# Score products of two key heads on the two row halves of the TensorE array, a ring of 16 exponential tiles, rewritten order tables, and moved loads at the seams of a two-layer fused kernel

## The chip, the cores and the metric

The program runs on the eight cores of one Trainium2 chip. Each core takes one sample of the batch (4096 latent tokens and 256 context tokens, 1024 wide) through both layers, and the cores exchange nothing. The time of a run is the device time of its slowest core, in microseconds. All instructions are placed by hand: each engine (TensorE or PE, VectorE or DVE, ScalarE or ACT, GpSimd or POOL, and SyncE or SP, which issues most of the transfers) runs its own list in order, and semaphores tie the lists together.

## The reference, cut to what matters

```python
# layer 0: h = rms_norm(x)*(1+scale)+shift;  x = x + gate * mixer_ab(h)
z = h @ w_in; u, v, g_a, x_b, g_b = split(z)          # mixer_ab, 5 blocks of 512
y_a = u * (spatial mix of layer_norm(v)) * silu(g_a)  # per chunk of 128 tokens
y_b = real(fft2(x_b over tokens and 128 channels)) * silu(g_b)
y = concat([y_a, y_b]) @ w_out
# layer 1: 16 query heads, 4 key heads, head size 64
q, k, v, g = split_c(h @ w_in_c); q, k = rope_2d(q), rope_2d(k)
s_ctx = einsum('bqkgd,bjkd->bkgqj', qb, k_ctx) * 64**-0.5   # 256 context keys
s_win = einsum('bqkgd,bjkd->bkgqj', qb, kb) * 64**-0.5      # keys within +-128, masked
p = sink_softmax(concat([s_ctx, s_win]), sink)
o = einsum('bkgqj,bjkd->bqkgd', p, vals)
x = x + gate * ((o * silu(g)) @ w_out_c)
return rms_norm(x, final_g)
```

The scores contract over a head size of 64, half of the 128 rows of the array.

## The kernel before, in words

**The opening.** SP loads the modulation weights `ada_w` in eight tiles for layer 0 (`awst`), the first four token tiles `xt`, small vectors and four more of each. PE forms the modulation (`ada`, line 467), turns it into columns (`modT_of`, line 476, four groups of four column blocks), transposes the first normed tokens (`turn`, line 515), and DVE writes them as `hT` (line 987). POOL loads the five blocks of `win` with a converting transfer (line 1292); the first is released by the landing of modulation tile 6.

**Stage 1** (`steps_1`) walks 8 groups of 512 tokens through `w_in`, with the context's work, the modulation of layer 1 and the scaling of the output weights (`wo`, `wt`) strewn in as "extra" steps. The five blocks of layer 1's projection weights, `winc`, are loaded by POOL as steps `wc` (line 1316), one after every second `wt` and the last at the end. The branch x_b goes to a scratch tensor in HBM and comes back as `XR` (eight transfers, SP line 1419).

**Stage 2** (`steps_2`) is the Fourier mixing: `S1` (line 680), `M2` (line 684), `S2` (lines 689 to 692), for four channel groups g. `S1` is the one place of the kernel in which matmuls use 64 of the 128 array rows: two passes of 64 columns, one on rows 0 to 63 and one on rows 64 to 127, write two different PSUM banks, eight times over. Around it stand `M2`, whole-array passes of 128 columns, and `dkv` (line 656) and `dkT` (line 664), which project and transpose the context's keys. DVE multiplies S2's result into `syb` (line 1149), and SP stores `syb` to `yT_scratch`. POOL zeroes a border of `TT` (line 1326) once stage 1's stores have landed. In the SP list, the loads of `yTg` (line 1476) and of the first four residual tiles `x1t` (line 1478) stand behind the store of `syb[2]` and a wait for its landing (`syl`, 2).

**Stage 3** is layer 1 together with layer 0's output product, in rounds of one 128-token tile each. What each engine does in a round is a table of words (`PE_ROUND`, `ACT_ROUND`, `DVE_ROUND`): a word names a step, its sub-block and the tile it works on relative to the round. `op` is layer 0's output product (line 718), `turn` the transposes of the normed tile (726), `q0 q1 kv g0 g1` the five blocks of layer 1's input product (737), `qT` and `kT` transposes of the rotated queries and keys (746, 754), `QK` the scores (766), `PV` the products with the values (784), `ogT` transposes (794), `out` the output product (802). Of `QK21-2` the 2 is the key head, the 1 the key block, and -2 the tile. A score takes one of three PSUM banks (`SC`); ACT turns it into `PT` by exp (line 925), DVE masks two of the three window blocks (1216). The products of 512 columns take turns on three banks (`Z`), which DVE empties, and transposes and PV on two (`X`). For the scores each key head has a 128-row stationary tile of which one half is zero: `krd`, `kTd` and `kcT` hold four heads of [64 data, 64 zero] rows, so that one 128-row pass picks its head out of a pair of query heads in `qT`.

```python
PT = [b.t("PT%d" % i, [128, 512], BF16) for i in range(12)]                # L316
lhs = kcT[:, kh, idx, :] if kind == "c" else kTd[:, kh, idx, :]            # L764
e.matmul(out=P.f[z][:], lhsT=lhs, rhs=qT[t % 3][:, c4:c4 + 4, :], ...)     # L766
```

## Time and profile before

| | us |
|---|---|
| median of 3 runs | 1485.12 |
| lowest and highest | 1339.72, 1500.61 |
| the profiled execution, device time | 1338.15 |
| its span on the slowest core | 1336.6 |
| spans of the eight cores | 1318.2 to 1336.6 |
| PE busy | 1218.7 (91%) |
| DVE, ACT, POOL busy | 802.0, 656.2, 429.3 (60%, 49%, 32%) |

The span runs from the first to the last instruction of a core; a busy time adds up the instructions of an engine, overlaps counted once. PE's instructions are pipelined: a matmul of 512 columns is shown with about 380 ns, but the next one begins some 216 ns after it, so a chain of work tells more than a busy time. The profiled execution belongs to the lower of the times shown, and everything below is reckoned against it.

### The profile page before, as it was taken

The numbers are of one execution on the slowest core, as the hardware profiler recorded it, in microseconds if no ns is written. First come the engines' busy times: TensorE is split into PE (matmuls) and PEld (weight loads), VectorE is DVE, ScalarE is ACT, GpSimd is POOL, SyncE is SP. The second block draws the span as 40 slices with busy tenths as digits, with TensorE's granted clock in tenths as the row PEclk, the third lists the DMA queues.
The fourth block names the chain that finished last, engine by engine and source line by source line (L and its number), as shares of the span: only waits on it lengthen the run. The fifth ranks groups of instructions, "written<-read, shape, count | busy, mean of one in ns | idle before, by whom it ended". The sixth has DMA issues, their size and how long they took to land.

```text
span 1336.6 us, 31144 instructions; the slowest of 8 cores (1318.2 to 1336.6 us)
## 1 busy us (share of the span) xinstructions
PE 1218.7 (91%) x9644; PEld 643.7 (48%) x9644; DVE 802.0 (60%) x1641; ACT 656.2 (49%) x1144; POOL 429.3 (32%) x569
## 2 busy tenths in 40 slices
PE   2788999989998966899999999999999999999985
PEld 0434445434444455445555555555555555555542
DVE  0334356644344345567777777777777777677763
ACT  1123132222122153267666676666766766667673
POOL 0124155322135410333343333333433334333321
PEclk9999999989899978899999999999999999999997
DMA  8978042375635955211021121211202102112001
GB/s 260 253 167 250 24 163 90 99 242 168 231 82 129 212 182 195 116 49 48 33 80 49 49 65 49 73 40 49 81 33 66 63 33 80 49 45 69 18 33 49
DMA packets 56453, 135.74 MB, mean 102 GB/s; under 512 B 5475, under 2 KB 34915, under 8 KB 50278
## 3 DMA queue, kind: packets, MB, share of 16 engines
q1 hardware_dynamic: 54278, 122.17, 28.1%
q0 software_dynamic: 2016, 11.57, 5.0%
q8 instruction: 85, 1.39, 0.4%
q14 instruction: 74, 0.61, 0.2%
HBM read 111.87 MB, written 33.42 MB: 109 GB/s over the span
## 4 chain that ended last, share of the span: by engine, by line
PE 78%; DMA 9%; issue 4%; DVE 3%; POOL 2%; SPq 2%; ACT 1%; DVEq 0%; POOLq 0%; ACTq 0%
PE p L737 21%; PE p L766 10%; PE p L502 9%; PE p L802 8%; PE p L718 8%; PE p L784 6%; PE p L494 4%; DMA xb_scratch<-s_xbo 2%; DMA s_XR<-xb_scratch 2%; DMA s_awst<-ada_w 2%; PE p L467 1%; PE p L726 1%; PE p L794 1%; DMA s_awstl<-ada_w 1%; PE p L746 1%
## 5 line engine op out<-in xcount | busy, mean ns | idle before, releaser
L925 ACT ACTIVATE s_PT<-p 128x512 bf16<-128x512 f32 x632 | 356.6, 601 | 195.0 <-PE p L766 184.3
L737 PE MATMUL p<-s_winc,s_hTl 128*128 128x512 bf16 x1280 | 296.4, 379 | 0.0
L1365 POOL TENSOR_TENSOR s_og<-s_on,s_sgl 128x256 bf16<-128x256 f32 x128 | 94.2, 736 | 355.5 <-DVE s_on L1232 355.5
L737 PEld LDWEIGHTS p<-s_winc,s_hTl 128*128 128x128 bf16 x1280 | 125.3, 98 | 147.6 <-issue 0.8
L502 PE MATMUL p<-s_hT,s_win 128*128 128x512 bf16 x768 | 179.9, 384 | 4.9 <-DMA s_win<-w_in_ab 4.9
L1216 DVE TENSOR_TENSOR s_PT<-s_PT,s_maskb 128x512 bf16<-128x512 bf16 x248 | 126.4, 521 | 29.4 <-ACT s_PT L925 28.6
L494 PE MATMUL p<-s_win,s_hT 128*128 128x512 bf16 x512 | 123.2, 392 | 17.1 <-DVE s_hT L987 10.5
L718 PE MATMUL p<-s_wout,s_yTg 128*128 128x512 bf16 x504 | 122.0, 385 | 9.2 <-DMA s_yTg<-yT_scratch 9.2
L766 PE MATMUL p<-s_qT,s_kTd 128*128 128x512 bf16 x376 | 128.0, 380 | 2.0 <-ACT s_PT L925 0.9
L802 PE MATMUL p<-s_wo,s_ogT 128*128 128x512 bf16 x512 | 122.5, 383 | 1.5 <-ACT s_ogT L932 1.5
L502 PEld LDWEIGHTS p<-s_hT,s_win 128*128 128x128 bf16 x768 | 74.5, 99 | 94.4 <-issue 14.9
L1357 POOL TENSOR_TENSOR s_qr<-s_ra,s_rb 128x512 bf16<-128x512 f32 x64 | 81.3, 1271 | 73.7 <-DVE s_rb L1198 73.7
L784 PE MATMUL p<-s_Vc,s_PT 128*128 128x65 bf16 x1024 | 87.1, 194 | 9.2 <-issue 3.5
L784 PEld LDWEIGHTS p<-s_Vc,s_PT 128*128 128x128 bf16 x1024 | 72.3, 98 | 46.6 <-issue 24.5
L766 PE MATMUL p<-s_qT,s_kcT 128*128 128x512 bf16 x256 | 92.3, 382 | 2.0 <-ACT s_PT L925 1.6
L784 PE MATMUL p<-s_Vp,s_PT 128*128 128x65 bf16 x1504 | 90.5, 193 | 0.0
L494 PEld LDWEIGHTS p<-s_win,s_hT 128*128 128x128 bf16 x512 | 50.0, 100 | 80.0 <-issue 27.6
L1275 POOL TENSOR_TENSOR s_ya<-s_svt,s_usg 128x512 bf16<-128x512 f32 x32 | 41.1, 1291 | 137.3 <-DVE s_svt L1069 129.2
L784 PEld LDWEIGHTS p<-s_Vp,s_PT 128*128 128x128 bf16 x1504 | 78.4, 98 | 0.0
L802 PEld LDWEIGHTS p<-s_wo,s_ogT 128*128 128x128 bf16 x512 | 50.5, 99 | 56.6 <-issue 4.9
L718 PEld LDWEIGHTS p<-s_wout,s_yTg 128*128 128x128 bf16 x504 | 47.7, 99 | 59.3 <-issue 12.1
L827 ACT CAST s_xbo<-p 128x512 bf16<-128x512 f32 x32 | 18.7, 585 | 108.3 <-PE p L494 88.1
(175 smaller groups left out, 1846.1 us busy)
## 6 DMA issues: line engine op xcount, KB each, us to landing
s_xt<-x SPq DMA_DIRECT2D x32, 512.0 KB, 9.1
s_x1t<-x SPq DMA_DIRECT2D x32, 512.0 KB, 3.6
out<-s_x1t SPq DMA_DIRECT2D x32, 512.0 KB, 2.7
s_awst<-ada_w SPq DMA_DIRECT2D x12, 1024.0 KB, 12.8
s_awstl<-ada_w SPq DMA_DIRECT2D x12, 1024.0 KB, 6.8
s_yTg<-yT_scratch SPq DMA_DIRECT2D x14, 512.0 KB, 4.8
s_win<-w_in_ab POOLq DMA_DIRECT2D x5, 1024.0 KB, 12.7
s_winc<-w_in_c POOLq DMA_DIRECT2D x5, 1024.0 KB, 10.8
```

What stands on the lines that cost most here:

```text
L494: i = e.matmul(out=P.f[z][:], lhsT=h[:, k, h0:h0 + 128], rhs=w[:, blk, k, :], start=k == 0, stop=k == 7)
L502: i = e.matmul(out=P.f[z][:, 0:nt], lhsT=win[:, blk, k, c * 128:(c + 1) * 128], rhs=h[:, k, :], start=k == 0, stop=k == 7)
L718: i = e.matmul(out=P.f[z][:], lhsT=lhs, rhs=wout[:, kk, k[1] * 512:(k[1] + 1) * 512], start=kk == 0, stop=kk == 7)
L737: i = e.matmul(out=P.f[z][:], lhsT=hT1[k % 2][:, kk, :], rhs=winc[:, blk, kk, :], start=kk == 0, stop=kk == 7)
L766: e.matmul(out=P.f[z][:], lhsT=lhs, rhs=qT[t % 3][:, c4:c4 + 4, :], start=True, stop=True).then_inc(P.full[z], 1)
L784: i = e.matmul(out=P.f[z][:, hl * 65:(hl + 1) * 65], lhsT=place(t, kh, bi)[0][:, hl * 128:(hl + 1) * 128], rhs=v_, start=bi == bl[0][0], s ...
L802: i = e.matmul(out=P.f[z][:], lhsT=ogT[t % 2][:, kk, :], rhs=wo1[:, kk, k[1] * 512:(k[1] + 1) * 512], start=kk == 0, stop=kk == 7)
L925: e.activation(out=pt[:], in_=P.f[z][:], func=AF.Exp, scale=0.125).then_inc(P.free[z], 1)
L1216: e.tensor_tensor(out=ap(pt, 0, [[128, 4], [1, 128]]), in0=ap(pt, 0, [[128, 4], [1, 128]]), in1=ap(maskb, key_block(k[0], k[2])[2] * 128, ...
L1275: e.tensor_tensor(out=ya[i % 3][:], in0=svt[svt_of[w, k] % 2][:], in1=usg[h % 2][:], op=ALU.mult).then_inc(*C.done("ym", (w, k)))
L1357: e.tensor_tensor(out=o_, in0=ap(t1[r % 2], 0, dims), in1=ap(t2[r % 2], 0, dims), op=ALU.add).then_inc(*C.done("rope", (w, k)))
L1365: e.tensor_tensor(out=og[t % 2][:, kh * 256:(kh + 1) * 256], in0=on_t[kh % 2][:], in1=sg1[t % 3][:, kh * 256:(kh + 1) * 256], op=ALU.mult) ...
```

## The change

- **Scores in pairs.** `QK` on PE becomes `QP`: one step issues two matmuls of 512 columns, of key head `pair` on array rows 0 to 63 and of `pair + 2` on rows 64 to 127, into two neighbouring banks. The zero halves go: `krd`, `kTd` and `kcT` hold two pairs instead of four heads, `kT` and `dkT` have two transposes instead of four, and POOL no longer zeroes `krd`.
- **Banks and ring.** Scores have four banks instead of three, the 512-column products two instead of three. `PT` is a ring of 16 (before 12), with the heads in the order 0, 2, 1, 3.
- **Tables.** All rounds are rewritten. A round of PE now holds 10 QP in five groups of two.
- **Seams.** In the opening, `modT` of each quarter follows its two modulation tiles, the first two `turn` steps stand ahead of the last tile, and the first `win` load is released by tile 5 instead of 6. The `wc` loads stand ahead of `wt` 0 to 3, one each. The border of `TT` no longer waits for the stores. The x1t loads follow the reload of `syb[0]`; the first `yTg` load follows the store of `syb[1]`; for tiles 0 and 1 `op` reads block 6 from `syb[2]` in SBUF, as block 7 from `syb[0]` before; `cosT`, `sinT` and the final gain stand behind.

```diff
-    PE_ROUND = ("out0-4 QK21-2 QK02-2 PV3-3 op1+1 kT-1 QK12-2 QK01-2 q0+0 q1+0 QK04-2 QK13-2 QK14-2 kv+0 QK03-2 "
...
+    PE_ROUND = ("QP10-3 QP00-2 g0-1 PV1-3 kT-1 op0+1 QP02-2 QP03-2 turn+0 out1-4 PV3-3 QP04-2 QP01-2 q0+0 q1+0 "
+               "ogT-3 qT-1 kv+0 PV2-2 QP12-2 QP13-2 PV0-2 op1+1 QP14-2 QP11-2 out0-3 g1+0")
...
+    DVE_ROUND = ("g1-1 xn+0 PV1-3 g0-1 kT-1 op0+1 turn+0 QK02-2 out1-4 PV3-3 QK22-2 QK24-2 q0+0 fin-4 QK04-2 q1+0 "
+               "kv+0 QK12-2 PV0-2 QK32-2 op1+1 QK14-2 PV2-2 out0-3 QK34-2")
...
-            extra += [("wt", k)] + ([("wlt", k + 2)] if k < 6 else []) + ([("wc", k // 2)] if k < 8 and k % 2 == 0 else []) + [("", 0)] * 3
-            extra += [("wc", 4)] if k == 7 else []
+            extra += ([("wc", k)] if k < 4 else []) + [("wt", k)] + ([("wlt", k + 2)] if k < 6 else []) + [("", 0)] * 2
+        extra += [("wc", 4)] + [("", 0)] * 8
...
-        i = 20 * t + 5 * kh + bi
-        return PT[i % 12], divmod((i - 12) // 5, 4) if i >= 12 else None
+        i = 20 * t + 5 * (0, 2, 1, 3)[kh] + bi
+        before = (i - 16) // 20, (0, 2, 1, 3)[(i - 16) // 5 % 4]
+        return PT[i % 16], before if i >= 16 else None
...
             ada(0, cb)
+            if cb == 2:
+                e.wait_ge(*C.at("sel", 0))
+            if cb in (2, 4, 6):
+                modT_of(0, cb // 2 - 1, mod0)
...
-        Z, SC, X = (0, 1, 2), (3, 4, 5), (6, 7)
+        Z, SC, X = (0, 1), (2, 3, 4, 5), (6, 7)
...
+            elif w == "QP":
+                _, pair, bi = k
                 kind, idx, mk = key_block(t, bi)
...
+                zn = [P.take(("s", t, kh, bi), SC[(n_s + kh // 2) % 4]) for kh in (pair, pair + 2)]
+                n_s += 2
+                for z, n in zn:
+                    wait(P.free[z], n)
+                for (z, n), r_ in zip(zn, (slice(0, 64), slice(64, 128))):
+                    lhs = kcT[r_, pair, idx, :] if kind == "c" else kTd[r_, pair, idx, :]
+                    e.matmul(out=P.f[z][:], lhsT=lhs, rhs=qT[t % 3][r_, 4 * pair:4 * pair + 4, :], start=True, stop=True
+                             ).then_inc(P.full[z], 1)
...
         e.wait_ge(*P.emptied(("mix", 7, 3)))
-        e.wait_ge(*C.at("sts", 31))
-        e.wait_ge(*C.at("stx", 31))
         e.wait_ge(*C.at("ym", ("mix", (7, 3))))
-        for j in range(29, 32):
-            e.wait_ge(*C.at("sty", j))
...
                 e.dma_start(out=syb[0][:], in_=d_sgb.ap()[:, 3, :]).then_inc(*C.landed("sgl", 3, 0))
+                for i in range(4):
+                    e.wait_ge(*P.filled(("M2", 1, i)))
+                for k in range(4):
+                    e.dma_start(out=x1t[k][:], in_=d_x.ap()[k * 128:(k + 1) * 128, :]).then_inc(*C.landed("xl", ("r", k), k))
...
+                e.dma_start(out=yTg[0][:, 0:6, :], in_=d_yT.ap()[:, 0:6, 0:256]).then_inc(*C.landed("yl", 0, 0))
```

The PE list in the middle of stage 3, before: the end of one round and the first products of the next, with the scores (L766, one 128-row pass each) strewn singly and in threes between output products (L718), key transposes (L754) and input products (L737).

```order
L718 MATMUL p<-s_wout,s_yTg_190 128x512 x8
L754 MATMUL p<-s_identB,s_krd_179 128x128 x4
L766 MATMUL p<-s_qT_214,s_kTd 128x512
L766 MATMUL p<-s_qT_214,s_kcT 128x512
L737 MATMUL p<-s_winc,s_hTl_219 128x512 x16
L766 MATMUL p<-s_qT_214,s_kTd 128x512 x3
L737 MATMUL p<-s_winc,s_hTl_219 128x512 x8
L766 MATMUL p<-s_qT_214,s_kTd 128x512
L766 MATMUL p<-s_qT_214,s_kcT 128x512 x2
L737 MATMUL p<-s_winc,s_hTl_219 128x512 x8
L766 MATMUL p<-s_qT_214,s_kcT 128x512
```

The same list of the change, also across a round's end: scores are now L782, the output products L733 and L819, the input products L752.

```order
L733 MATMUL p<-s_wout,s_yTg_193 128x512 x8
L782 MATMUL p<-s_qT_205,s_kTd 128x512 x2
L782 MATMUL p<-s_qT_205,s_kcT 128x512 x2
L819 MATMUL p<-s_wo_67,s_ogT_183 128x512 x8
L752 MATMUL p<-s_winc,s_hTl_207 128x512 x8
L782 MATMUL p<-s_qT_205,s_kcT 128x512 x2
L782 MATMUL p<-s_qT_203,s_kcT 128x512 x2
L752 MATMUL p<-s_winc,s_hTl_207 128x512 x8
```

Four half-array matmuls stand together each time, two pairs, with one to three whole-array products between the groups.

The SP list at the end of stage 2, before: the transfers behind the store of `syb_73` (g 0).

```order
L1459 DMA yT_scratch<-s_syb_73 128x4096
L1464 DMA s_syb_73<-sgb_scratch 128x4096
L1459 DMA yT_scratch<-s_syb_165 128x4096
L1468 DMA s_maskf<-wmask 128x256
L1469 DMA s_esink<-sink_logit 128x16
L1470 DMA s_fg<-final_g 128x1024
L1459 DMA yT_scratch<-s_syb_166 128x4096
L1476 DMA s_yTg_190<-yT_scratch 128x7x256
L1476 DMA s_yTg_191<-yT_scratch 128x7x256
L1478 DMA s_x1t_186<-x 128x1024
L1478 DMA s_x1t_187<-x 128x1024
```

And in the change.

```order
L1477 DMA yT_scratch<-s_syb_73 128x4096
L1482 DMA s_syb_73<-sgb_scratch 128x4096
L1486 DMA s_x1t_188<-x 128x1024
L1486 DMA s_x1t_189<-x 128x1024
L1486 DMA s_x1t_190<-x 128x1024
L1486 DMA s_x1t_191<-x 128x1024
L1477 DMA yT_scratch<-s_syb_165 128x4096
L1490 DMA s_maskf<-wmask 128x256
L1491 DMA s_esink<-sink_logit 128x16
L1495 DMA s_yTg_192<-yT_scratch 128x6x256
L1477 DMA yT_scratch<-s_syb_166 128x4096
L1497 DMA s_cosT<-rope_cos 128x2048
```

The four x1t loads have moved ahead of two stores of `syb`, and the first `yTg` load ahead of one.

## Rows read from the trace of the kernel before

**Rows 1.** The page, part 1: busy us (share of the span) and instructions

```profile
PE 1218.7 (91%) x9644; PEld 643.7 (48%) x9644; DVE 802.0 (60%) x1641; ACT 656.2 (49%) x1144; POOL 429.3 (32%) x569
```

**Rows 2.** Chain that ended last: start us, us, what; two starts of q0, 22 rounds apart

```profile
714.33 3.45 PE p L737 x16
...
1247.22 3.45 PE p L737 x16
```

**Rows 3.** The same chain, close up, one round

```profile
786.95 3.45 PE p L737 x16
790.40 0.65 PE p L766 x3
...
795.37 0.14 issue
...
796.70 0.45 PE p L794 x8
...
799.09 0.61 PE p L784 x20
```

**Rows 4.** Busy time in that round (columns in the first row)

```profile
core 1: us, PE busy (x) PEld busy (x) DVE busy (x) ACT busy (x) POOL busy (x), PEclk, DMA share, GB/s
786.95:811.11 24.16, 24.02 (x201) 12.93 (x200) 18.03 (x40) 16.42 (x30) 8.60 (x12) 1.00 0.13 44
```

**Rows 5.** Timeline of PE in stage 2: start us, us, engine, line, operation, rows*columns, shape, count

```profile
501.18 0.62 PE L684 MATMUL p<-s_fc,s_GT 128*128 128x128 bf16 x8
501.73 0.41 PE L680 MATMUL p<-s_tab,s_XR 64*128 64x64 bf16 x16
502.07 0.40 PE L664 MATMUL p<-s_identB,s_krd 128*128 128x128 bf16 x4
```

**Rows 6.** Timeline of DVE in that round, pieces of the queue

```profile
789.16 0.68 DVE L1194 TENSOR_TENSOR s_ra<-p,s_cosT 128x512 f32<-128x512 f32 x1
789.76 0.41 DVE L1196 TENSOR_TENSOR s_rb<-p,s_sinT 128x256 f32<-128x256 f32 x1
...
794.51 1.58 DVE L1170 SCALAR_TENSOR_TENSOR s_xnl<-s_x1t,s_ss,s_Arow 128x1024 bf16<-128x1024 f32 x1
...
797.00 0.42 DVE L1232 TENSOR_TENSOR s_on<-p,s_den 128x256 f32<-128x256 f32 x1 [0.17 <-DVE s_den L1226]
```

**Rows 7.** Timeline of DVE at the seam of stages 2 and 3

```profile
522.61 0.80 DVE L1149 TENSOR_TENSOR s_syb<-p,s_syb 128x512 bf16<-128x512 f32 x1
...
536.29 1.29 DVE L1167 TENSOR_TENSOR s_x1t<-p,s_x1t 128x512 f32<-128x512 f32 x2 [12.63 <-DMA s_x1t<-x]
...
542.71 1.23 DVE L1180 TENSOR_TENSOR s_hTl<-p,s_AB 128x1024 bf16<-128x1024 bf16 x1 [1.44 <-PE p L726]
```

**Rows 8.** Chain that ended last, at the same seam

```profile
525.64 10.48 DMA s_x1t<-x
542.53 3.41 PE p L718 x8
545.95 8.79 PE p L737 x40
```

**Rows 9.** Chain that ended last, in the opening

```profile
23.03 20.63 DMA s_awst<-ada_w
...
46.74 6.96 PE p L476 x32
...
60.29 1.90 PE p L494 x8
...
76.59 12.66 DMA s_win<-w_in_ab
89.49 3.19 PE p L502 x8
```

**Rows 10.** Transfers from 0 to 60 us, busy tenths of the engines in 40 slices

```profile
DMA  0397999998998989879999999999999999899999
```

**Rows 11.** Timeline at the end of stage 1: POOL, PE

```profile
444.84 0.64 POOL L1316 DMA_DIRECT2D s_winc<-w_in_c  x1
...
452.89 0.64 POOL L1316 DMA_DIRECT2D s_winc<-w_in_c  x1
...
476.79 0.61 PE L680 MATMUL p<-s_tab,s_XR 64*128 64x64 bf16 x16 [3.48 <-DMA s_XR<-xb_scratch]
...
480.84 0.15 POOL L1326 MEMSET s_TT<- 128x64 bf16 x1 [1.90 <-DMA yT_scratch<-s_ya]
```

**Rows 12.** Timeline of PE near the end

```profile
1305.23 0.38 PE L766 MATMUL p<-s_qT,s_kcT 128*128 128x512 bf16 x1 [0.68 <-ACT s_PT L925]
```

**Rows 13.** Page, part 5: count | busy us, mean ns | idle before, releaser

```profile
L925 ACT ACTIVATE s_PT<-p 128x512 bf16<-128x512 f32 x632 | 356.6, 601 | 195.0 <-PE p L766 184.3
```

**Rows 14.** The `winc` loads, line 1316, from issue to landing

```profile
DMA to landing us min/median/max: 10.1/10.8/13.7
```

**Rows 15.** Transfers from 440 to 485 us

```profile
DMA packets 2777, 9.29 MB, mean 206 GB/s; under 512 B 354, under 2 KB 1762, under 8 KB 1880
```

**Rows 16.** Chain that ended last, around 391 us

```profile
391.26 10.71 DMA xb_scratch<-s_xbo
```

More of the change, by code:

```diff
@@ L416, in rounds @@
                 t = r + ahead
-                if 0 <= t < NT and (name != "QK" or key_block(t, sub[1])):
+                if 0 <= t < NT and (name not in ("QK", "QP") or key_block(t, sub[1])):
                     out.append((name, (t,) + sub if sub else t))
@@ L662, in pe @@
                 e.wait_ge(P.free[z], n)
-                for kh in range(4):
+                for kh in range(2):
                     i_ = e.transpose(out=P.b[z][:, kh * 128:(kh + 1) * 128], in_=ap(krd[g], kh * 128, [[1, 128]]), identity=identB[:])
@@ L716, in pe @@
                 for kk in range(8):
-                    lhs = yTg[t // 2 % 2][:, kk, t % 2 * 128:(t % 2 + 1) * 128] if t >= 4 or kk < 7 else syb[0][:, t * 128:(t + 1) * 128]
+                    if kk == 7 and t < 4 or kk == 6 and t < 2:
+                        lhs = syb[0 if kk == 7 else 2][:, t * 128:(t + 1) * 128]
+                    else:
+                        lhs = yTg[t // 2 % 2][:, kk, t % 2 * 128:(t % 2 + 1) * 128]
                     i = e.matmul(out=P.f[z][:], lhsT=lhs, rhs=wout[:, kk, k[1] * 512:(k[1] + 1) * 512], start=kk == 0, stop=kk == 7)
@@ L752, in pe @@
                 wait(P.free[z], n)
-                for kh in range(4):
+                for kh in range(2):
                     i = e.transpose(out=P.b[z][:, kh * 128:(kh + 1) * 128], in_=ap(krd[k % 2], kh * 128, [[1, 128]]), identity=identB[:])
                 i.then_inc(P.full[z], 1)
-            elif w == "QK":
-                _, kh, bi = k
+            elif w == "QP":
+                _, pair, bi = k
                 kind, idx, mk = key_block(t, bi)
-                z, n = P.take(("s",) + k, SC[n_s % 3])
-                n_s += 1
                 wait(*P.emptied(("qT", t)))
                 wait(*(P.emptied(("dkT", bi, 0)) if kind == "c" else P.emptied(("kT", t + bi - 3))))
-                wait(P.free[z], n)
-                lhs = kcT[:, kh, idx, :] if kind == "c" else kTd[:, kh, idx, :]
-                c4 = 4 * (kh % 2)
-                e.matmul(out=P.f[z][:], lhsT=lhs, rhs=qT[t % 3][:, c4:c4 + 4, :], start=True, stop=True).then_inc(P.full[z], 1)
+                zn = [P.take(("s", t, kh, bi), SC[(n_s + kh // 2) % 4]) for kh in (pair, pair + 2)]
[6 more added lines that the diff above has]
+                             ).then_inc(P.full[z], 1)
             elif w == "PV":
@@ L796, in pe @@
             elif w == "out":
[L797 removed]
+                z, n = P.take(("lo",) + k, Z[n_z % 2])
                 n_z += 1
@@ L881, in act @@
                 e.wait_ge(*P.filled((w, g, i)))
-                e.copy(out=ap(kcT, g * 128, [[256, 4], [1, 128]]), in_=ap(P.b[z], 0, [[128, 4], [1, 128]])).then_inc(P.free[z], 1)
+                e.copy(out=ap(kcT, g * 128, [[256, 2], [1, 128]]), in_=ap(P.b[z], 0, [[128, 2], [1, 128]])).then_inc(P.free[z], 1)
             elif w == "M2":
@@ L1014, in dve @@
             ada(0, cb, mod0[:, cb * 256:(cb + 1) * 256])
-            if cb >= 4:
-                norm(cb - 4)
-        for q in range(4):
-            modT_of(0, q)
-        z, n = P.of("swT")
-        e.wait_ge(*P.filled("swT"))
-        e.tensor_copy(out=ap(swT, 0, [[1, 512]]), in_=P.f[z][:]).then_inc(P.free[z], 1)
+            if 3 <= cb < 7:
+                norm(cb - 3)
+            if cb in (2, 4, 6):
+                modT_of(0, cb // 2 - 1)
+            if cb == 5:
+                z, n = P.of("swT")
+                e.wait_ge(*P.filled("swT"))
+                e.tensor_copy(out=ap(swT, 0, [[1, 512]]), in_=P.f[z][:]).then_inc(P.free[z], 1)
+        modT_of(0, 3)
         n_v = 0
```

108 lines of the change are left out of this document (56 added, 52 removed).

## Prediction

> **What bounds the kernel now.** The page's first part shows PE busy for 1218.7 of 1336.6 us, DVE for 802.0 and ACT for 656.2 [rows 1]. That is an average over stages, so the chain of work that ended last was read next. From about 546 us on it is one PE instruction behind another. It gives the period of stage 3: q0 starts at 714.33 and, 22 rounds on, at 1247.22 [rows 2], so a round is 24.22 us. The close view of one round says what is in it [rows 3]: 16 passes of 512 columns take 3.45 us, which is 0.216 each, and three scores take 0.65, again 0.216 each. A score that uses half of the array's rows costs as much as any other. A PV takes 0.61, eight transposes 0.45. The sum of a round is 9 products of 8 passes (15.5), 20 scores (4.3), four PV (2.4) and 28 transposes (1.6), together 23.9; the other 0.3 of 24.22 is waiting such as the 0.14 of issue ahead of a PV. In the same round DVE is busy 18.03, ACT 16.42, and the granted clock is 1.00, the 2.4 GHz level [rows 4]. So what PE sheds in a round shortens the round, until DVE, the next, is reached.
>
> Outside the rounds the chain goes through transfers in three places. In the opening it waits 20.63 us for `awst` and 12.66 for `win` [rows 9], with the transfer engines close to full all along [rows 10]. At the end of stage 1 PE waits for `XR` until 476.79, while two of the `winc` loads are under way [rows 11]. At the seam of stages 2 and 3, DVE's last product into `syb` starts at 522.61 and its next work at 536.29, after 12.63 us of waiting for x1t [rows 7], which the chain shows as a transfer of 10.48 [rows 8].
>
> **Scores in pairs: does a pair cost one pass?** No score here runs on half of the rows, but S1 of stage 2 does, in the same manner: rows 0 to 63 and 64 to 127 in turn, into two banks. Its 16 passes of 64 columns show 0.41 from the first start to the last end [rows 5]. Four transposes show 0.40 and eight M2 passes 0.62, so a pass adds 0.055 to 0.06 and the last one lasts 0.22 from start to end; S1's 64-column pass, shorter, lasts about 0.19. That leaves 0.22 for 15 starts, 0.015 apart: a pair in 0.029. At 2.4 GHz 64 columns are 0.027. The two halves do run together. I take a pair of 512-column scores as one pass of 0.216. The bound on the other side is no overlap, two passes.
>
> **What a visit to half rows costs.** The same three rows price the change of shape. M2's eighth start is at 501.18 + 7 x 0.057 = 501.58; S1 starts at 501.73, 0.15 later instead of 0.057, so entering costs about 0.10. S1's last start is near 501.95; the transposes start at 502.07, 0.12 later instead of 0.03, so leaving costs about 0.09. A visit costs 0.19. At whole-array work of one shape nothing of the kind shows: products and scores follow without a gap [rows 3]. The order shows five visits of two pairs in a round, so 5 x 0.19 = 0.95. Bounds: 0, if a long product hides the preparation that short passes leave bare, and 0.33 a visit, if each change must wait out the whole tail of a 512-column pass (0.38 shown less 0.216, so 0.165, twice), which is 1.65 a round. I take the measured 0.19, since both its sides are the shapes in question but for the number of columns.
>
> The Trainium skill, TensorEngine Tiling, Key Properties, says that changing the tiling mode, not just the tile, drains the engine; by that rule the upper bound is the one to expect. The 0.10 of the trace agrees with the rule in kind.
>
> **The round.** Ten passes go, 10 x 0.216 = 2.16. Two of four key transposes go, 0.11. The visits add 0.95. Net 1.32, so 24.22 becomes 22.90, with the 0.3 of waiting kept. DVE's 18.03 falls by perhaps 0.1 (half of the `kTd` copy), which is 79% of the new round, or 82% with the hand-offs of 0.17 inside each PV [rows 6]. Does anything wait with two Z banks instead of three? The third product must find the first one's bank emptied. The longest evacuation is q0's on DVE, 0.68 + 0.41 + 0.41, less overlaps 1.3 [rows 6], under the 1.73 of the product between; the risk is a long instruction ahead of it (xn, 1.58, same rows). The tightest place by the tables is out1, which needs g0's bank: g0 waits for ACT's tanh behind g1 and four exponentials (about 0.8 + 4 x 0.6 after the round's start, then 1.4 for tanh and DVE: 4.7), and out1 comes at 0.6 + 1.7 + 0.6 + 0.1 + 1.7 + 0.6 + 0.45 = 5.8. One us is left. Score banks: a group's four exponentials take 2.4 (0.60 each) [rows 13], and the nearest groups start 2.9 apart. So no new wait is priced in. It pays in the rounds that PE bounds, those that score tiles 0 to 29. In the last two PE waits for ACT's exponentials [rows 12], and fewer passes buy nothing. 30 x 1.32 = 39.6 us.
>
> **The seam of stages 2 and 3.** The x1t loads now go out some 20 us ahead, and for tiles 0 and 1 nothing waits for the landing of `syb[2]`. What is late next is the end of S2 itself: DVE ends at 523.4, op(0,0) runs 1.73, and DVE adds both halves from about 525.4 to 527.8, instead of 536.29 to 537.58: 9.8 earlier. From there to the evacuated transposes, at 543.94, the chain took 6.3 us [rows 7] and stays: square, rstd, scaling, transposes, evacuation. The 3.41 of an op at half clock that stood ahead of q0 [rows 8] no longer does. So q0 starts near 534.4 instead of 545.95, 11.5 earlier. That op is run later (1.7), and the first q0 now runs at 1.2 GHz in its place (1.7). Net 8. Bounds: 3, if x1t or the first `yTg` lands late because 2 MB of x share the queue with the reload of `syb[0]`, and 11.5.
>
> **The opening.** Three of the four `modT` groups (6.96 for four) go under the wait for `awst`, and the first transposes too, so `hT` could be ready 6 to 7 us sooner. But what PE waits for at 89.49 is the last `win` block [rows 9], behind transfers that already fill the engines [rows 10]. The first `win` load goes out 3 us sooner. I take 3; bounds 0 and 7.
>
> **The end of stage 1.** One `winc` load of 10 to 14 us [rows 14] leaves the stretch in which XR comes in, which held two. Of 9.3 MB moved there [rows 15] it is about 1. The border of `TT` loses a wait of 1.9 [rows 11]. I take 2 in all; bounds 5 gained and 4 lost, since the other four loads now crowd the stretch from 380 to 420, where a store of xb already took 10.71 [rows 16].
>
> **The sum.** 1336.6 - 39.6 - 8 - 3 - 2 = 1284.0 of span; the device time is 1.55 above the span (1338.15 against 1336.6), so 1285.5, say 1285. The profiled execution stands 0.1% under the lowest run shown and 10% under the median of three (1485.12); the sum is made, and the forecast stated, on the level of the profiled one.
>
> **The rivals.**
> - *Visits cost nothing* (0.12): the round is 21.95, 28.5 us better, 1257. For it: long products could hide what 64- and 128-column passes leave bare. Against: the gap stands between ready instructions.
> - *Visits cost the whole tail* (0.14): 1.65 a round in place of 0.95, 21 us worse, 1306. By the skill's rule on drained modes, above, this is the case; the 0.10 in the trace speaks against so much.
> - *Long halves do not overlap* (0.06): only the transposes are saved and the visits paid, +0.84 a round, +25 with seams of -13: 1350, no change. Against: 0.015 a pass in S1. For: S1's passes are short, and its banks are written for 0.2 us at a time.
> - *Evacuation becomes the bound, slower* (0.05): two Z banks, all of them emptied by DVE. If an evacuation stands behind a 1.58 instruction when its product ends, the fill after next waits up to 1.58 + 1.4 - 1.73 = 1.25; with xn, fin and turn all hitting, 3.7 a round, so 26.6, and 30 x 2.4 - 13 = +59, 1397. It decides from about 2.7 a round on. Against: the walk above finds none, and DVE is idle a fifth of the round. The Trainium skill, TensorEngine Tiling, PSUM Bottleneck, warns that tiling speeds up TensorE and not the emptying of PSUM; a mild form of it, one place of 0.6 a round, would give 1303.
> - *The seams give nothing* (0.03 by itself): 1298.
>
> **How the numbers follow.** The forecast, pairs at one pass and visits near 0.2, with the seams within their bounds, has 0.60, and by itself spans 1270 to 1300. The range takes in the free visits (1257, less some 3 for the seams) and the dear ones with poor seams (1306 + 10): 1254 to 1316. Left out are the two cases above it, 0.11, and the tails of the others. About 2% is what a measurement can tell from no change: 1311. Faster by more: 0.60 + 0.12 + 0.03 and most of the dear visits, 0.08, together 0.83. Within 2%: the halves that do not overlap, 0.06, and the dear visits with poor seams, 0.06, together 0.12. Slower: 0.05.
>
> **What would show it.** Right: scores in twos with starts 0.216 or less apart per pair, 0.1 extra on either side of a group of four, rounds of 22.9, x1t no longer a releaser at the seam, q0 near 530 to 535. Wrong: pairs 0.43 apart; PE waiting for DVE ahead of a product (Z banks) or for ACT ahead of a pair; DVE over 95% busy in a round; stores of xb that hold ACT between 380 and 420.

## The result, and the profile after

The changed kernel takes 1296.12 us (median of 4 runs, 1292.36 to 1299.72). The kernel before, run beside it, has a median of 1413.85 us: 1339.72, 1342.58, 1485.12 and 1500.61. In the last two the cores of a die ran at a lower granted clock, which happens in some executions whatever the kernel, and the comparisons leave such runs out: the ratio is 0.9662, with a 95% interval of 0.9614 to 0.971. That is 3.4% faster.

Profiled, the changed kernel took 1296.76 us with a span of 1295.2; before it was 1338.15 and 1336.6. So 41.4 us of span went. The forecast was 52.6. The page, part 1 and two lines of part 5, beside [rows 1, 13]:

```profile
PE 1182.5 (91%) x9576; PEld 597.7 (46%) x9576; DVE 819.2 (63%) x1641; ACT 634.7 (49%) x1144; POOL 434.9 (34%) x567
...
L946 ACT ACTIVATE s_PT<-p 128x512 bf16<-128x512 f32 x632 | 330.3, 603 | 142.8 <-PE p L782 141.6
...
L1238 DVE TENSOR_TENSOR s_PT<-s_PT,s_maskb 128x512 bf16<-128x512 bf16 x248 | 160.2, 657 | 4.1 <-ACT s_PT L946 3.8
```

The chain of work that ended last, in order of time (start us, us, what), at the first op products and at q0 of tiles 0, 3, 30 and 31:

```profile
525.88 4.95 PE p L733 x16
...
538.23 7.31 PE p L752 x24
...
592.83 3.56 PE p L752 x16
...
1204.38 3.56 PE p L752 x16
...
1226.01 3.56 PE p L752 x16
```

From tile 3 to tile 30 are 27 rounds in 611.55 us, 22.65 each; before it was 24.22 [rows 2]. The same chain within one round, and the busy times of that round, which answer to [rows 3, 4]:

```profile
796.14 0.54 PE p L782 x4
796.68 3.56 PE p L752 x16
...
801.14 1.73 PE p L752 x8
802.86 0.60 PE p L801 x20
803.47 0.54 PE p L782 x4
804.00 0.71 PE p L801 x20
804.72 1.73 PE p L733 x8
806.45 0.54 PE p L782 x4
806.98 1.83 PE p L819 x8
```

```profile
796.68:819.33 22.65, 22.65 (x200) 11.37 (x200) 18.60 (x40) 15.70 (x30) 8.91 (x11) 1.00 0.21 72
```

Line 782 is the pairs. Four half-row scores take 0.54: two passes of 0.216 are 0.43, and 0.11 is the entry. What follows a visit is 0.10 longer than the same work elsewhere: a product of eight passes 1.83 instead of 1.73, a PV 0.71 instead of 0.60, two products 3.56 instead of 3.45. So a pair costs one pass, and a visit 0.21. PE is busy in the whole of the 22.65, and no wait is left.

The span, cut at three marks (the last product into `syb` on DVE, q0 of tile 3, q0 of tile 31), with the forecast's terms put to the stretch they fell in. Its 30 rounds are shared out by where the scores stand: of the 632 score matmuls 26 come ahead of q0 of tile 3 (1.3 rounds), 560 between q0 of tile 3 and q0 of tile 31 (28 rounds), and the rest behind.

| stretch | before | after | change | forecast |
|---|---|---|---|---|
| start to the last product into `syb` | 522.6 | 524.6 | +2.0 | -5 (opening 3, stage 1 2) |
| from there to q0 of tile 3 | 70.9 | 68.2 | -2.7 | -9.7 (seam 8, 1.3 rounds 1.7) |
| q0 of tile 3 to q0 of tile 31 | 675.2 | 633.2 | -42.0 | -37.0 (28 rounds of 1.32) |
| from there to the end | 67.9 | 69.2 | +1.3 | -0.9 (0.7 of a round) |
| sum | | | -41.4 | -52.6 |

The rounds gave more than forecast, and all the rest together gave nothing. This holds beyond the two profiled cores: on the mean of all eight cores the four changes are +0.4, 0.0, -42.1 and -0.1. Four views show what became of the rest. First the opening, PE's timeline and then the chain, beside [rows 9]: the first product on `hT` starts at 56.84 instead of 60.29, but a load of the next x tiles, 39.00 us long, now ends ahead of the last `win` load, and the product that waits for the last `win` block starts at 91.92 instead of 89.49.

```profile
56.84 5.43 PE L497 MATMUL p<-s_win,s_hT 128*128 128x512 bf16 x15 [1.46 <-DVE s_hT L1008]
```

```profile
27.86 39.00 DMA s_xt<-x
...
74.05 17.62 DMA s_win<-w_in_ab
...
91.92 3.15 PE p L505 x7
```

Second, PE's timeline from 538 to 594 us, only instructions that waited, with the wait and its releaser in brackets:

```profile
538.23 7.31 PE L752 MATMUL p<-s_winc,s_hTl 128*128 128x512 bf16 x24 [1.65 <-DVE s_hTl L1202]
...
554.85 3.61 PE L752 MATMUL p<-s_winc,s_hTl 128*128 128x512 bf16 x16 [1.74 <-DVE s_hTl L1202]
569.77 0.39 PE L782 MATMUL p<-s_qT,s_kcT 64*128 64x512 bf16 x2 [0.45 <-ACT s_PT L946]
571.00 3.61 PE L752 MATMUL p<-s_winc,s_hTl 128*128 128x512 bf16 x16 [0.84 <-DVE s_hTl L1202]
587.41 1.89 PE L733 MATMUL p<-s_wout,s_yTg 128*128 128x512 bf16 x8 [1.89 <-DMA s_yTg<-yT_scratch]
592.20 0.39 PE L782 MATMUL p<-s_qT,s_kTd 64*128 64x512 bf16 x2 [1.33 <-ACT s_PT L946]
```

From q0 of tile 0 to q0 of tile 3 the kernel before took 47.6 us (545.95 to 593.52), the changed one 54.6 (538.23 to 592.83). Behind q0 the waits are 1.74 + 0.45 + 0.84 + 1.89 + 1.33 = 6.25, and 24 passes took 7.31 instead of 24 x 0.216 = 5.2, since the granted clock there was at its lower level, 1.2 GHz, for more than half of the time (mean 0.72):

```profile
538.23:545.54 7.31, 7.31 (x25) 2.86 (x26) 2.71 (x6) 0.00 (x0) 1.39 (x2) 0.72 0.00 0
```

Third, the border of `TT` at the end of stage 1 waits for nothing now (1.90 in [rows 11]), POOL's timeline:

```profile
475.73 0.16 POOL L1347 MEMSET s_TT<- 128x64 bf16 x1
```

Fourth, in stage 1, where the `winc` loads were moved to, ACT stands still longer for a store of xb, and now PE waits for ACT. ACT's timeline and then PE's:

```profile
402.66 0.59 ACT L844 CAST s_xbo<-p 128x512 bf16<-128x512 f32 x1 [11.72 <-DMA xb_scratch<-s_xbo]
```

```profile
403.39 3.57 PE L505 MATMUL p<-s_hT,s_win 128*128 128x512 bf16 x8 [3.82 <-ACT s_xbo L844]
```

In the kernel before ACT's wait there was 7.28, and PE waited for no `xbo`. The stretch around it, from one 40-pass product of `win` and `hT` to the next (383.87 to 432.04 in the changed kernel, 387.77 to 431.59 before), took 48.2 us instead of 43.8 on the profiled cores, at a mean granted clock of 0.89 instead of 0.96.

### The profile page after: what moved, and what is told of

It reads as the page before. It is cut to its first block, busy times and chain, and to the rows that moved or that the text cites. A ratio compares the mean times of both kernels' runs of the same rounds, so it can differ in the third digit from the quotient of the medians.

```text
span 1295.2 us, 30943 instructions; the slowest of 8 cores (1277.5 to 1295.2 us)
## 1 busy us (share of the span) xinstructions
PE 1182.5 (91%) x9576; PEld 597.7 (46%) x9576; DVE 819.2 (63%) x1641; ACT 634.7 (49%) x1144; POOL 434.9 (34%) x567
## 4 chain that ended last, share of the span: by engine, by line
PE 78%; DMA 9%; DVE 3%; issue 3%; POOL 2%; SPq 2%; ACT 1%; DVEq 0%; POOLq 0%; ACTq 0%
PE p L752 22%; PE p L505 11%; PE p L819 9%; PE p L733 9%; PE p L782 6%; PE p L801 6%; PE p L497 5%; DMA s_xt<-x 3%; PE p L741 1%; DMA s_win<-w_in_ab 1%; PE p L470 1%; PE p L811 1%; DMA s_awstl<-ada_w 1%; PE p L761 1%; DMA yT_scratch<-s_ya 1%
## 5 line engine op out<-in xcount | busy, mean ns | idle before, releaser
L946 ACT ACTIVATE s_PT<-p 128x512 bf16<-128x512 f32 x632 | 330.3, 603 | 142.8 <-PE p L782 141.6
L752 PE MATMUL p<-s_winc,s_hTl 128*128 128x512 bf16 x1280 | 299.4, 381 | 4.2 <-DVE s_hTl L1202 4.2
L1383 POOL TENSOR_TENSOR s_og<-s_on,s_sgl 128x256 bf16<-128x256 f32 x128 | 100.6, 786 | 344.9 <-DVE s_on L1254 344.9
L752 PEld LDWEIGHTS p<-s_winc,s_hTl 128*128 128x128 bf16 x1280 | 119.1, 98 | 160.5 <-issue 33.5
L1238 DVE TENSOR_TENSOR s_PT<-s_PT,s_maskb 128x512 bf16<-128x512 bf16 x248 | 160.2, 657 | 4.1 <-ACT s_PT L946 3.8
L1375 POOL TENSOR_TENSOR s_qr<-s_ra,s_rb 128x512 bf16<-128x512 f32 x64 | 105.2, 1643 | 98.3 <-DVE s_rb L1220 98.3
L819 PE MATMUL p<-s_wo,s_ogT 128*128 128x512 bf16 x512 | 125.0, 389 | 1.5 <-ACT s_ogT L953 1.5
L733 PE MATMUL p<-s_wout,s_yTg 128*128 128x512 bf16 x500 | 119.6, 382 | 5.2 <-DVE s_syb L1171 3.3
L1216 DVE TENSOR_TENSOR s_ra<-p,s_cosT 128x512 f32<-128x512 f32 (+1 forms) x96 | 57.1, 595 | 32.1 <-PE p L752 26.5
L819 PEld LDWEIGHTS p<-s_wo,s_ogT 128*128 128x128 bf16 x512 | 46.9, 99 | 63.3 <-issue 19.7
L828 ACT ACTIVATE s_sgo<-p 128x512 bf16<-128x512 f32 x32 | 18.9, 598 | 103.4 <-PE p L505 79.9
L733 PEld LDWEIGHTS p<-s_wout,s_yTg 128*128 128x128 bf16 x500 | 45.7, 98 | 51.2 <-issue 7.1
```

Source lines behind the costliest of these rows:

```text
L733: i = e.matmul(out=P.f[z][:], lhsT=lhs, rhs=wout[:, kk, k[1] * 512:(k[1] + 1) * 512], start=kk == 0, stop=kk == 7)
L752: i = e.matmul(out=P.f[z][:], lhsT=hT1[k % 2][:, kk, :], rhs=winc[:, blk, kk, :], start=kk == 0, stop=kk == 7)
L819: i = e.matmul(out=P.f[z][:], lhsT=ogT[t % 2][:, kk, :], rhs=wo1[:, kk, k[1] * 512:(k[1] + 1) * 512], start=kk == 0, stop=kk == 7)
L946: e.activation(out=pt[:], in_=P.f[z][:], func=AF.Exp, scale=0.125).then_inc(P.free[z], 1)
L1216: e.tensor_tensor(out=ap(t1[r % 2], 0, [[64, nh], [1, 64]]), in0=ap(P.f[z], 0, [[64, nh], [1, 64]]), in1=ap(cosT, k * 64, [[0, nh], [1, 64 ...
L1238: e.tensor_tensor(out=ap(pt, 0, [[128, 4], [1, 128]]), in0=ap(pt, 0, [[128, 4], [1, 128]]), in1=ap(maskb, key_block(k[0], k[2])[2] * 128, ...
```

## The experiments

The total of a run moves by some 4 us with the start of stage 2, which differs from core to core (the last product into `syb` starts between 509.6 and 524.6 on the eight cores of the changed kernel) and from execution to execution. The stretches behind it hardly do. So each run is read twice: by its time, and by the mean over its eight cores of the stretch "last product into `syb` to q0 of tile 3", which holds seam and first rounds and is called the start-up here. It is 67.9 us before, 67.9 in the changed kernel, and 67.9 when that was run again.

**r1: pairs and tables without the seams.** The opening, the placing of the `wc` steps, POOL's waits and SP's order at the seam are put back:

```diff
-                if kk == 7 and t < 4 or kk == 6 and t < 2:
+                if kk == 7 and t < 4:
-                for k in range(4):            # SP, g == 0: x1t loads (now again at g == 2)
-            if cb in (2, 4, 6):               # PE, DVE: modT between the ada steps
+        for q in range(4):
+            modT_of(0, q, mod0)
-        extra += [("wc", k)] if k < 4 ...     # wc k ahead of wt k
```

> Keeps pairs, tables, ring and bank split; opening, end of stage 1 and the seam of stages 2 and 3 are as before the change. Theory A (the seam moves are worth their 7.7 us up to the first q0, and the 7 us lost behind it, at the yTg load of tile 4, belong to the tables): q0 of tile 0 near 546, q0 of tile 3 some 54.6 later, near 600, time near 1304. Rival B (the seam moves give nothing, since the wait for yTg ends at a time that something else fixes): q0 of tile 3 near 593, time near 1296. Rounds of 22.65 by both.

Ratio to before 0.9695 (0.9655 to 0.9734); the times behind it are 1296.30, 1301.93 and 1303.12. The chain of the profiled core has q0 of tiles 0 and 3 where theory A put them:

```profile
544.68 7.30 PE p L744 x24
...
598.66 3.56 PE p L744 x16
```

The first three rounds take 54.0 without any move at the seam, so the 6 to 7 us that they lost belong to the new tables. The start-up is 74.4 us, 6.5 more than before and 6.5 more than with the seam moves. So the seam moves do give 6.5 us, and they pay for the tables' first rounds. (The fence shows the edit in part; the `win` release and the waits that go with these moves are put back too.) The totals alone, 4 us apart on the average, would not have told A from B.

**r2: the yTg load of tile 4 first.**

```diff
+                if k == 4:
+                    e.wait_ge(*C.at("syl", 3))
+                    for t in (0, 1):
+                        for cb in range(2):
+                            e.wait_ge(*P.filled(("op", t, cb)))
+                    e.dma_start(out=yTg[0][:], in_=d_yT.ap()[:, :, 512:768])...
```

> The yTg load for tiles 4 and 5 goes out ahead of the x1t load of tile 4 and waits only for the products of tiles 0 and 1. Theory A (this load is what PE waits 7 us for at 580): the wait goes, x1t of tile 4 is next, perhaps 2 us, so 4 to 6.5 us are won: 1290 to 1292. Rival B (x1t of tile 4, which must wait for the last read of syb[0], holds DVE and the Z bank just as long): 1296, with DVE waiting for x1t in the trace.

Ratio 0.9663 (0.9609 to 0.9716), from 1290.32 and 1299.36. The wait for `yTg` is gone, but from q0 of tile 0 to q0 of tile 3 it is still 52.8 us on the mean core, against 54.3 in the changed kernel: 1.5 won, not 4 to 6.5. The chain had shown this load as 6.59 us, but PE's timeline had the wait as 1.89: PE had 5.6 us of other work between op(3,1) and op(4,0). The price of a link in the chain is not its length. In the profiled run q0 of tile 3 stands at 586.60, mostly because q0 of tile 0 already stood at 533.08.

**r3: full rows in the new tables.**

```diff
-                for (z, n), r_ in zip(zn, (slice(0, 64), slice(64, 128))):
+                for (z, n), r_ in zip(zn, (slice(0, 128), slice(0, 128))):
```

> Each score of a pair runs over all 128 rows of the array (it adds the scores of both heads, so the numbers of the attention differ); order, banks, waits and evacuations are those of the pairs. Theory A (a pair of half-row scores costs one pass, and the 0.1 us on either side of a group is the change of shape): a group of four costs 0.86 with nothing beside it, the round is 22.65 + 2.16 - 1.05 = 23.76, the time 1296 + 29 x 1.11 = 1328. Rival B (the 0.1 comes from the waits ahead of the group, whatever its shape): round 24.8, time 1358. Rival C (the tables alone make the gain): round near 22.7, time 1296.

Two rows of its chain, q0 of two tiles in succession, and one group of scores with the products around it:

```profile
1162.88 3.45 PE p L752 x16
...
1186.63 3.45 PE p L752 x16
```

```profile
797.12 0.86 PE p L782 x4
797.99 1.73 PE p L752 x8
...
803.48 1.73 PE p L819 x8
```

The scores of this kernel are wrong, since each adds two heads; it is for the time alone. The round is 23.75, as theory A had it (23.76), the time of the profiled run 1324.92 and the ratio 0.9899 (0.9865 to 0.9933), within 2% of the kernel before. The same matmuls in the same places with the same waits show no 0.11 ahead and no 0.10 behind once they use all rows: what costs is the change of shape. And 23.75 is 24.22 less 0.11 for two transposes and less 0.36. So the 0.3 of waiting, which the forecast had kept, goes with the new order, the ring and the banks; which of them it is, no run separates.

**r4: the ring of 12.**

```diff
-        return PT[i % 16], before if i >= 16 else None
+        return PT[i % 12], before if i >= 12 else None
```

> The ring of exponentials has 12 tiles instead of 16, all else as in the changed kernel. Theory A (the ring is what lets PE run without a wait: with 12, the exponentials of head 2 wait for the PV of head 3 of the tile before, and the score banks stay full): PE waits ahead of the third group, 0.5 to 2 us a round, 1310 to 1355. Rival B (12 are enough, the missing wait comes from the tables): 22.65 a round, 1296.

The times behind the ratio are 1355.99, 1356.74 and 1372.37, the ratio 1.0162 (1.0087 to 1.0236): slower than before, by 0.9% at least; whether by 2% is open. A round is 24.60, and the waits of ACT and PE from 700 to 1200 us (waiting line, what it waited for: us, times, longest) name the cause: exponentials wait for a PV to free their tile, and PE then waits for the exponentials.

```profile
1156.78 3.56 PE p L752 x16
...
1181.38 3.56 PE p L752 x16
```

```profile
ACT s_PT L946 <- PE p L801: 85.3, 61, 2.1
```

```profile
PE p L782 <- ACT s_PT L946: 27.6, 20, 1.4
```

In the changed kernel neither wait is there in this stretch. Theory A, its loss at the upper end. In this order the ring of 16 carries 1.95 us a round; with 12 tiles the same tables lose some 16 us instead of gaining 42. An order made for 12 tiles was not tried.

**r5: ten visits of one pair.**

```diff
-"QP10-3 QP00-2 g0-1 ... QP02-2 QP03-2 turn+0 ... QP04-2 QP01-2 q0+0 ... QP12-2 QP13-2 PV0-2 ... QP14-2 QP11-2 out0-3"
+"QP10-3 g0-1 QP00-2 ... QP02-2 turn+0 QP03-2 ... QP04-2 q0+0 QP01-2 ... QP12-2 PV0-2 QP13-2 ... QP14-2 out0-3 QP11-2"
```

> The same pairs in ten visits of one pair instead of five of two; each second pair stands one instruction group later on PE. Theory A (a visit to half rows costs 0.11 on entering and 0.10 on leaving, whatever stands beside it): 5 more visits are 5 x 0.21 = 1.05 a round, 22.65 becomes 23.70, the time 1296 + 29 x 1.05 = 1326. Rival B (the price hangs on the number of half-row instructions, not on visits): 22.65, 1296. Rival C (whole tail of 0.165 on each side where products follow): 24.3, 1344.

Its chain, the same product of two rounds in succession:

```profile
796.44 1.83 PE p L733 x8
798.27 0.32 PE p L782 x2
...
820.16 1.83 PE p L733 x8
```

A round is 23.72, forecast by theory A 23.70. A pair by itself takes 0.32, again 0.216 and 0.11. PE waits for nothing there. The best run is 1330.95, where theory A had 1326, and the ratio 0.9948 (0.9915 to 0.9981), within 2% of the kernel before. With ten visits most of the gain is gone. Rivals B and C are out.

**r6: the opening put back, all else as changed** (the opening's part of r1's edit).

> The opening is as before the change, all else as after. Theory A (the new opening makes x tiles 4 to 7 and so the last win loads late): the product that waits for the last win block starts on the mean core near 88.2 as before, not 90.9, and the end of stage 2 comes 1 to 2.7 us earlier: 1293 to 1295. Rival B (stage 1 absorbs it): end of stage 2 unchanged on the mean core, 1296.

Ratio 0.9659 (0.9629 to 0.9688), the same as with the new opening. The product behind `win` starts at 90.9 on the mean core, which theory A did not expect, and the last product into `syb` at 520.0. This run alone decides nothing. Over all profiled executions the four with the old opening (before, r1, r6, r8) start that product at 88.2, 88.3, 90.9 and 89.4, mean 89.2, and the ten with the new one between 90.1 and 93.3, mean 91.7. That speaks for a loss of some 2.5 us there; at the end of stage 2 it is within the scatter (517.2 against 518.7). That the new opening gains 3 is not borne out; that it loses is likely, and not shown.

**r7: first rounds rearranged**, r2's edit and

```diff
+    for L in (L_PE, L_DVE):
+        L.remove(("op", (3, 1)))
+        L.insert(L.index(("op", (3, 0))) + 1, ("op", (3, 1)))
+        for k in range(4):
+            L.remove(("turn", k))
+            L.insert(L.index(("op", (k + 1, 0))), ("turn", k))
```

> Only the first rounds of stage 3 change: yTg of tile 4 is loaded ahead of x1t of tile 4, op(3,1) stands right behind op(3,0), and the transposes of tiles 0 to 3 stand ahead of the op of the next tile. Theory A (the 6.4 us that the first three rounds lost against before are waits that the new tables leave bare where no scores and PV stand between: 1.74 and 0.84 for hT, 1.89 for yTg, 1.3 for exponentials, and 2.1 of the lower clock): from q0 of tile 0 to q0 of tile 3 50 to 51 us instead of 54.2, 1292. Rival B (the waits move on to evacuations and exponentials): 53 to 54, 1296.

Theory A fell. From q0 of tile 0 to q0 of tile 3 it is 53.1 us, no better than r2, the start-up is 68.4, and the times are 1300.18 and 1303.22. There is no ratio for this run. PE's timeline from 560 us on shows the waits that came in their place:

```profile
569.38 0.61 PE L747 MATMUL p<-s_identB,s_xnl 128*128 128x128 bf16 x8 [0.69 <-DVE s_xnl L1198]
575.09 0.39 PE L788 MATMUL p<-s_qT,s_kcT 64*128 64x512 bf16 x2 [1.11 <-ACT s_PT L952]
...
590.19 0.61 PE L747 MATMUL p<-s_identB,s_xnl 128*128 128x128 bf16 x8 [1.39 <-DVE s_on L1260]
595.43 0.39 PE L788 MATMUL p<-s_qT,s_kTd 64*128 64x512 bf16 x2 [1.76 <-ACT s_PT L952]
```

And the op that used to run while PE waited for `xnl` of tile 0 now stood between the transposes and q0, which came 15.3 us after the last product into `syb` instead of 13.6.

**r8: r7 with the old opening.**

> The edit of the first rounds and the opening of before together. If both theories A hold they add: 1289 to 1291. If the opening is absorbed it is as the edit of the first rounds alone, 1292; if neither works, 1296.

Ratio 0.9632 (0.9606 to 0.9658), times of 1292.57 to 1294.26; the last product into `syb` came early in this execution (514.8 on the mean core), the start-up took as long as in r7. Better than r6 by 0.3%, within both intervals, and the 1289 to 1291 of both theories together is not reached; nothing new follows.

**r9: the first two output products split.** They read `syb[0]` only in their last pass; the other seven passes go ahead of the wait for the end of stage 2, into the banks that come free first. r2's edit is in.

```diff
-        for i in range(4):
-            e.wait_ge(*P.emptied(("S2", 3, i)))
+        for g, i in [(2, 0), (2, 1), (2, 2), (2, 3), (3, 0)]:
+            e.wait_ge(*P.emptied(("S2", g, i)))
+                    if t == 0 and kk == 7:
+                        break
+                if k == (0, 1):               # now wait for all of S2(3), then pass 7 of both
```

> yTg of tile 4 ahead of x1t of tile 4, and the first two output products of stage 3 run 7 of their 8 passes each before the wait for the end of stage 2; only the passes that read syb[0] stay behind it. Theory A (what stands between the end of stage 2 on DVE and q0 is the two products of 4.95 us at the lower clock, then the chain square, rstd, scaling, transposes): from the last product into syb to q0 of tile 0 about 9.5 us on the mean core instead of 13.6; with the 1.2 of the yTg load 5 us less than the changed kernel, 1291. Rival B (yTg[0] itself lands too late for the passes to run early): 12.5 to 13.6, 1295.

As theory A had it: from the last product into `syb` to q0 of tile 0 it is 9.6 us on the mean core (forecast 9.5), and the start-up is 62.5. The ratio is 0.9638 (0.9586 to 0.969); the end of stage 2 came late in this execution (522.3), so the time shows less than the stretch.

**r10: and PE kept busy.** r9 with 14 products ahead of the first transposes and 6 ahead of q0 of tile 0:

```diff
+                    for _ in range(14):
+                        e.matmul(out=P.f[SC[3]][:], lhsT=identB[:], rhs=wout[:, 0, 0:512], start=True, stop=True)
```

> As the split products, with 14 products of 512 columns ahead of the first transposes and 6 ahead of q0 of tile 0 that write a free bank and that nobody reads. They stand where PE waits (3.0 and 1.65 us). Theory A (the first 24 passes of stage 3 take 7.3 to 8.3 us instead of 5.2 because PE stood idle just before): the clock stays at 2.4 GHz and q0, q1, kv of tile 0 take 5.2; 2 to 3 us less than without them, 1288. Rival B (they take as much as they give, since they too run at 1.2 GHz and delay the transposes): no gain, 1291 to 1293.

The 24 passes of q0, q1 and kv of tile 0, busy times and granted clock, first in r9, then in r10:

```profile
541.94:549.44 7.50, 7.50 (x25) 2.92 (x26) 2.71 (x6) 0.00 (x0) 1.39 (x2) 0.71 0.05 20
```

```profile
540.27:545.72 5.45, 5.45 (x25) 2.37 (x26) 2.71 (x6) 0.00 (x0) 1.50 (x2) 1.00 0.01 3
```

The clock stays at 2.4 GHz, and the 24 passes take 5.45 instead of 7.50. The start-up is 60.8 us, 1.7 less than in r9, so the unread products take little of it back. Ratio 0.9624 (0.956 to 0.9688). The time (1292 to 1295) is above the 1288 expected, since the end of stage 2 was late again (519.4); theory A holds for the stretch.

**r11 and r12: the best version and the changed kernel, on the same chip.** r10 and the transposes of tiles 1 and 2 ahead of the op of the next tile, in PE's and DVE's tables, which takes the 1.74 and 0.84 of waiting:

```diff
+    for L in (L_PE, L_DVE):
+        for k in (1, 2):
+            L.remove(("turn", k))
+            L.insert(L.index(("op", (k + 1, 0))), ("turn", k))
```

> All that helped in one kernel: yTg of tile 4 first, the split output products, the 14 + 6 products that keep PE busy, and the transposes of tiles 1 and 2 ahead of the op of the next tile, so that their evacuation of 1.2 us lies beside an op. Theory A (the seam and the first rounds are what is left): from the end of stage 2 to q0 of tile 3 59 us instead of 68.1, time 7 to 9 us under the changed kernel on the same chip. Rival B (a later wait of the first exponentials takes it back): 61 or more, 5 us or less.

> The changed kernel itself, on the same chip as the one before it: 0.966 of the kernel before, as first measured, by all theories. It is here to set the best version against it and to give eight more cores of the same rows (from the last product into syb to q0 of tile 3: 68.1 us).

r11: ratio 0.9634 (0.9607 to 0.9661), r12: 0.9697 (0.9674 to 0.9719), where the same kernel first had 0.9662 (0.9614 to 0.971). So ratios measured at different times can differ by some 0.3% by themselves, and only these two are set against each other. The intervals do not touch: the best version is 0.65%, some 8 us, under the changed kernel. The start-up is 60.4 us against 67.9, so 7.5 of the 8 lie where the edits are; it is 1.4 more than theory A named and less than rival B. The last edit gave 0.3 of them; the tables' wait moved to a later one, as in r7.

## Why the prediction was right and wrong

**The direction and the time** came out: 1285 was forecast with a range of 1254 to 1316, and it is 1296. In part this is luck. 11.2 us of the forecast gain of 52.6 are not there, and the terms miss by more than that: the rounds between q0 of tile 3 and q0 of tile 31 gave 5.0 more than forecast and all the rest 16.2 less. Three steps failed most: the waiting in a round was kept, the rounds ahead of q0 of tile 3 were not priced for new waits, and the opening was taken as a gain. A fourth fault is the base. The sum was made against the profiled 1338.15, where 1285 is 4.0% less, while 1285 against the medians shown, 1485.12 and now 1413.85, is 13% or 9% less, where 3.4% was measured. The text named the level, but the forecast that holds across both is the ratio, 0.960, for which 0.9662 was measured.

**A pair is one pass: right.** 0.32 for a pair by itself and 0.54 for two, both 0.216 a pair with an entry of 0.11. The two matmuls of a pair show 0.39 together and one of 512 columns shows 0.38, so they start even closer than the 0.015 of the short passes on two halves [rows 5].

**A visit costs 0.19: right.** It is 0.21 (0.11 in, 0.10 out), by the rows and by r5, where five more visits cost 23.72 - 22.65 = 1.07; r3 shows that the change of shape is the cause. The rival of 0.33 is out: 0.21 is nearer to the forecast. The Trainium skill (TensorEngine Tiling, Key Properties) says that changing the mode drains the engine. The trace agrees in that each change costs, 0.1 us here; that is less than the 0.165 of a long pass's tail, by which the prediction had read the rule.

**The 0.3 of waiting is kept: wrong.** This is the term of the round that failed. r3 shows 0.36 gone with full-row scores in the new order, ring and banks. So the round is 24.22 - 2.16 - 0.11 + 1.05 - 0.36 = 22.64, measured 22.65. The forecast took new tables as a mere change of names. It never asked what the ring of 16 was for: r4 shows that with 12 tiles these tables would have been a loss.

**No new wait from two Z banks: right** in the steady round. PE's waits there are nil. The rival of a bound by evacuation is out, although DVE's time in a round rose from 18.03 to 18.60 instead of falling by 0.1.

**"It pays in the rounds that PE bounds, those that score tiles 0 to 29": wrong up to q0 of tile 3,** and this is the step that failed most. What is scored there is 1.3 rounds, a gain of 1.7 by the sum, and no loss was priced. The stretch from q0 of tile 0 to q0 of tile 3 cost 6.7 more (54.3 against 47.6 on the mean core); of these some 2.1 are the lower clock in q0's passes, which the forecast had counted, as 1.7, in the seam. The walk for new waits was made in the steady round only. There an `out` product, a PV and two pairs of scores lie between the transposes of a tile and its q0; in the first rounds they do not exist yet, and the new table puts the transposes right ahead of q0 (before, they stood at the end of the round ahead, with an op between them and q0, as [rows 8] has it for tile 0), and the 1.2 us of their evacuation lie bare. r1 shows that this loss comes with the tables alone. r7 shows that moving the transposes and one op does not bring it back: the exponentials and DVE are the next to be waited for.

**The seam, net 8: right in size, wrong in its path.** r1 against the changed kernel gives 6.5 for all that lies between the end of stage 2 and q0 of tile 3. q0 itself came 7.7 earlier in the profiled cores, not the 11.5 named, with the end of stage 2 there 2.0 later. The x1t wait is gone, as said. What was next was named too (the end of S2, then the op), but the op was put at 1.73 us, where two of them at the lower clock took 4.95, and r9 shows that just these passes were the way: splitting them off took 4.0 us.

**The opening, 3 gained: wrong,** in sign as far as the executions tell. `hT` did come sooner, by 3.45 us. But the load of the x tiles went out into engines that were full [rows 10] and took 39 us, and the norms behind it stand ahead of the last two `win` loads on POOL. The first of these went out at 70.83 instead of 66.63; the last went out sooner, at 74.05 instead of 76.59, but took 17.62 instead of 12.66. The forecast had written down that PE waits for `win` and then took a gain all the same; the queue that the earlier norms push aside was not followed.

**The end of stage 1, 2 gained: the gain came, and ahead of it a loss.** In the executions with the old waits (before and r1) the first product on `XR` is 52.5 and 52.8 us ahead of the last one into `syb`; in the twelve others 48.9 to 51.4, mean 50.2. Those two also have the old places of the `winc` loads and the old order of SP's list, so which edit gave the 2.5 is not shown. Earlier in stage 1 the stores of xb did get in the way, a sign that the forecast had named for its being wrong: in nine of those twelve executions PE waits for `xbo` in stage 1 on one core or more, 2.2 to 5.0 us on the worst, and in the changed kernel that core, with 3.82, is the slowest; in before and r1 no core waits more than 0.3. The mean over the cores is small, 0.5 in the changed kernel, but the time is that of the slowest core. What the old places would win there, no run shows by itself.

**The tail:** the forecast's 0.7 of a round is not there. The +1.3 of the table is of the profiled cores; on the mean of the eight cores the stretch from q0 of tile 31 to the end takes 67.9 before and 67.8 after. No run was made on it.

## What to carry to other kernels

Price a new order three times: in the steady round, in the first rounds, where some of the steps that cover a wait do not exist, and in the last. Say beside which time a forecast stands: a level of 1285 means 4% beside one of the times shown and 13% beside their median. A wait of PE is to be read from PE's own timeline: in the chain a load of 6.59 us stood for a wait of 1.89, and removing it gave 1.5. When scores over a contraction of 64 are paired on the two row halves, group the pairs: at 0.21 us a visit, five visits leave 1.1 of the 2.2 us won in a round, and ten leave next to none.
